# One chunk of depthwise-convolution taps as diagonal products on TensorE, and modulation units moved between the pointwise chunks

## The chip, the cores and the metric

The kernel runs on one core of a Trainium2 chip. The metric is the device time in microseconds (us) of one execution, as the median over runs. One execution of each kernel is also recorded by the hardware profiler; the times and rows below come from that one.

## The reference

The reference is one step of a two-layer diffusion trunk over 512 sample tokens (a grid of 8 rows of 64) and 128 prompt tokens, D = 1024, everything in float32. Layer 0 mixes tokens with a Conformer convolution, layer 1 with a Mamba-2 scan; each is followed by a mixture of 16 experts. What matters here is the first mixer and the modulation vectors:

```
def ada_mod(cvec, w, b):
    m = jax.nn.silu(cvec) @ w + b                 # w is 1024 x 6144 in each layer
    return jnp.split(m[..., None, :], 6, axis=-1)
...
    u = h @ pw1_w + pw1_b                         # 1024 -> 2048
    a, g = jnp.split(u, 2, axis=-1)
    u = a * jax.nn.sigmoid(g)
...
    v = depthwise_conv2d(grid, dw_w, dw_b, kh, kw)   # 31 taps along a row, per channel
    v = jax.nn.silu(layer_norm(v, ln_g, ln_b))
    return v @ pw2_w + pw2_b
```

## The kernel before

Features lie on the 128 partitions in 8 chunks of 128; 640 tokens (512 sample, 128 prompt) lie along the free axis. Weights come from memory as one stream of "units" of 2 MB (`w_stream`), into a ring of R = 3 slots. SyncE issues the loads strictly in the order of the stream: `load(u)` waits until unit u-3, which held the same slot, is used up, and no later load is issued before it. `U_ADA` and `U_PW1` say which unit numbers carry modulation weights (12 units for each layer) and which the first pointwise product (4 units, two chunks of output each). Before, layer 0's modulation units are 0-3, 6, 7, 9, 10, 12-15, layer 1's are 16-27, and the pointwise units are 4, 5, 8, 11.

Each engine's program is written by hand, and waits on semaphores.

- TensorE: `ada_mm(L, u)` multiplies one modulation unit into a row (16 matmuls of 512 columns, 32 weights wide each), ScalarE copies the row out (`ada_row`), `ada_tr(L, u)` turns it into columns (4 small products), and ScalarE adds the bias (`ada_bias`). `pw1(c)` makes chunk c: 2 halves of 8 pairs of matmuls (512 and 128 columns). ScalarE takes its two halves out of PSUM (`pw1_evac`): the linear half into the padded buffer `upad`, the gate half with a sigmoid into `sig`.
- VectorE multiplies the two (`glu`), and then makes all 31 taps of a chunk as a chain of multiply-adds over 640 elements (L1309), the chunks grouped as `CONV_DVE` says: 0, then 1 and 2, then 3 and 4, then 5, 6 and 7.
- Then TensorE, behind all 24 modulation units and `gates(0)` (which spreads the gate vector over partitions, L444), sums the eight convolved chunks for the mean (L495 and L496); VectorE subtracts it (L1318, L1320), TensorE sums the squares, VectorE and ScalarE normalise, and the second pointwise product and layer norm follow, one behind the other.

TensorE's order around the change, before: four pointwise chunks, units 4 and 5 of layer 0's modulation, chunks 4 and 5, units 6 and 7, chunks 6 and 7, and then all the rest of the modulation in one run (`for u in range(8, 12)` and `for u in range(12)`).

Of the kernel before, what the change touches and what calls it, by code (L numbers as in the profile page):

```python
# [11 lines left out]
ACT = mybir.ActivationFunctionType  # L12
AX = mybir.AxisListType

P = 128
# [4 lines left out]
TOK = NT * P  # L20
SAMPLE = NS * P
# [3 lines left out]
TAPS = 31  # L25
HALO = TAPS // 2
GRID_W = 64
# [14 lines left out]
NB = 4  # L42
HALVES = 12

CONV_DVE = ((0,), (1, 2), (3, 4), (5, 6, 7))
CONV_ORDER = [c for cs in CONV_DVE for c in cs]


U_ADA = (tuple(range(0, 4)) + (6, 7, 9, 10) + tuple(range(12, 16)), tuple(range(16, 28)))
U_PW1 = (4, 5, 8, 11)  # L50
U_PW2 = 28
U_MOE0 = 30
U_SSD = U_MOE0 + 6 * EXPERTS
# [47 lines left out]
def build(nc, w_stream, x_in, params, consts, router, w_dt, ln_rows, pw2_b, ssd_rows, state_in, y_out, state_out,  # L101
          h_rows, z_rows):
    ctx = ExitStack()
    with ctx:
# [6 lines left out]
        bank = [ctx.enter_context(nc.psum_tensor(f"bank{i}", [P, 512], F32)) for i in range(8)]  # L111
# [46 lines left out]
        upad = take("conv", KC, ROWS, PITCH)  # L158
        v = take("conv", KC, TOK)
        sig = take("conv", KC, TOK)  # L160
        csil = take("conv", KC, 32)
        sq = take("conv", 2, TOK)
        rstd = take("conv", TOK)
# [82 lines left out]
        ident = cst[:, C_ID:C_ID + P]  # L246
# [5 lines left out]
        def par_v(name, *shape):  # L252
# [13 lines left out]
        landed = [sem(f"slot_landed{i}") for i in range(R)]  # L266
        gathered = [sem(f"gathered{i}") for i in range(2)]
        x_back = [sem(f"x_back{t}") for t in range(NT)]
        names = """wo_high wo_low yT_low lgT_ready logits_tr pool_step csil_zero x_loaded par_loaded cst_loaded wr_loaded ln_loaded pwb_loaded ssdp_loaded state_loaded
            dve_step act_step adab_ready cond_ready ada_mm mrow_ready ada_tr mT_ready  # L270
            hT_tr hTs_ready hTp_ready gate_mm gate_ready upad_zero pw1_done glu_a glu_sig conv_ready mean_mm centered
            sq_ready var_mm var_ready rstd_ready normed v_ready f_mm f_added ln_stat ln_normed ln_scaled x_ready
# [99 lines left out]
        def _(pe):  # L372
# [18 lines left out]
            def ada_tr(L, u):  # L391

                pe.wait_ge(s["mrow_ready"], 12 * L + u + 1)
                if 12 * L + u >= 2:
                    pe.wait_ge(s["mT_ready"], 4 * (12 * L + u - 1))
                for i in range(4):
                    ins = pe.matmul(bank[6 + u % 2][:, 2 * i:2 * i + 2], mrow[:, u % 2, i * P:(i + 1) * P], fold,
                                    start=True, stop=True)
                ins.then_inc(s["ada_tr"], 1)

            def pw1(c):

                for part in range(2):
                    i = 2 * c + part
                    w = unit_wait(U_PW1[c // 2], 0)
                    if i >= 2:
                        pe.wait_ge(s["glu_a"], i - 1)
                    o = 256 * part + P * (c % 2)
                    for k in range(KC):
                        lw = w[:, k, o:o + P]  # L410
                        pe.matmul(bank[i % 2][:, :], lw, hT[:, k, 0:SAMPLE], start=(k == 0), stop=(k == KC - 1))  # L411
                        ins = pe.matmul(bank[2 + i % 2][:, 0:P], lw, hT[:, k, SAMPLE:TOK],
                                        start=(k == 0), stop=(k == KC - 1))
                    ins.then_inc(s["pw1_done"], 1)

            def build_hT(b, behind=None):

                if b == 0:
                    pe.wait_ge(s["x_loaded"], 16)
                else:  # L420
                    pe.wait_ge(s["x_ready"], 5 * b)
                for k in range(KC):
                    if k >= 2:
                        pe.wait_ge(s["hTs_ready"], 8 * b + k - 1)
                        pe.wait_ge(s["hTp_ready"], 8 * b + k - 1)
                    for t in range(NT):
# [37 lines left out]
            ada_tr(0, 3)  # L464
            build_hT(0)
            hT_whole(0)
            for c in range(4):
                pw1(c)
            ada_mm(0, 4)
            ada_mm(0, 5)  # L470
            ada_tr(0, 4)
            pw1(4)
            ada_tr(0, 5)
            pw1(5)
            ada_mm(0, 6)
            ada_mm(0, 7)
            ada_tr(0, 6)
            pw1(6)
            ada_tr(0, 7)
            pw1(7)  # L480
            for u in range(8, 12):
                ada_mm(0, u)
                if u > 8:
                    ada_tr(0, u - 1)
            ada_tr(0, 11)
            for u in range(12):
                ada_mm(1, u)
                if u:
                    ada_tr(1, u - 1)
            ada_tr(1, 11)  # L490
            gates(0)
            pe.wait_ge(s["glu_a"], 16)
            for i, k in enumerate(CONV_ORDER):
                pe.wait_ge(s["conv_ready"], i + 1)
                pe.matmul(bank[0][:, :], mean_w, v[:, k, 0:SAMPLE], start=(i == 0), stop=(i == KC - 1))  # L495
                ins = pe.matmul(bank[2][:, 0:P], mean_w, v[:, k, SAMPLE:TOK], start=(i == 0), stop=(i == KC - 1))  # L496
            ins.then_inc(s["mean_mm"], 1)
# [326 lines left out]
        def _(act):  # L824
# [10 lines left out]
            def ada_bias(L, u):  # L835

                act.wait_ge(s["ada_tr"], 12 * L + u + 1)
                if L == 0 and u == 0:
                    act.wait_ge(s["adab_ready"], 4)
                for i in range(4):  # L840
                    c = 4 * u + i
                    A(mT[:, L, c, :], bank[6 + u % 2][:, 2 * i:2 * i + 2], ACT.Identity,
                      bias=ada_bT[:, 48 * L + c:48 * L + c + 1]).then_inc(s["mT_ready"], 1)

            def pw1_evac(c):

                for part in range(2):
# [11 lines left out]
                    else:  # L859
# [2 lines left out]
                        step.sync()  # L862
                        A(sig[:, c, SAMPLE:TOK], b[:, 0:P], ACT.Sigmoid, bias=bias).then_inc(s["glu_a"], 1)

            def hT_evac(b):
                L, sh = b // 2, shift_part(b)
                act.wait_ge(s["mT_ready"], 48 * L + (16 if b == 0 else 48))
                for k in range(KC):
                    act.wait_ge(s["hT_tr"], 8 * b + k + 1)
                    A(hT[:, k, 0:SAMPLE], bank[k % 2][:, :], ACT.Identity, bias=mT[:, L, sh + k, 0:1],  # L870
                      scale=mT[:, L, sh + 8 + k, 0:1]).then_inc(s["hTs_ready"], 1)
# [29 lines left out]
            ada_bias(0, 3)  # L901
            hT_evac(0)
            act.wait_ge(s["upad_zero"], 1)
            for c in range(4):
                pw1_evac(c)
            ada_row(0, 4)
            ada_row(0, 5)
            ada_bias(0, 4)
            pw1_evac(4)
            ada_bias(0, 5)  # L910
            pw1_evac(5)
            ada_row(0, 6)
            ada_row(0, 7)
            ada_bias(0, 6)
            pw1_evac(6)
            ada_bias(0, 7)
            pw1_evac(7)
            for u in range(8, 12):
                ada_row(0, u)
                if u > 8:  # L920
                    ada_bias(0, u - 1)
            ada_bias(0, 11)
            for u in range(12):
                ada_row(1, u)
                if u:
                    ada_bias(1, u - 1)
            ada_bias(1, 11)
            gate_evac(0)
            for k in range(KC):
# [308 lines left out]
        def _(dve):  # L1238
            V = nc.vector
# [56 lines left out]
            hT_evac(0)  # L1296

            for chunks in CONV_DVE:
                for c in chunks:
                    glu(c, V, step, s["glu_sig"], CONV_ORDER.index(c) + 1)  # L1300
                for k in range(TAPS):
                    for j, c in enumerate(chunks):
                        out, shifted = taps(c)
                        if k == 0:
                            step(V.tensor_scalar(out, shifted(0), dw_w[:, c, 0:1], dw_b[:, c:c + 1], ALU.mult, ALU.add))
                            continue

                        step.sync(len(chunks) - 1 - (j if k == TAPS - 1 else 0))
                        ins = V.scalar_tensor_tensor(out, shifted(k), dw_w[:, c, k:k + 1], out, ALU.mult, ALU.add)  # L1309
                        if k < TAPS - 1:  # L1310
                            step(ins)
                        else:
                            ins.then_inc(s["conv_ready"], 1)

            dve.wait_ge(s["conv_ready"], len(CONV_ORDER))
            dve.wait_ge(s["mean_mm"], 1)
            for k in range(KC):
                step(V.tensor_tensor(v[:, k, 0:SAMPLE], v[:, k, 0:SAMPLE], bank[0][:, :], ALU.subtract))  # L1318
# [414 lines left out]
```

## Time and profile before

| | us |
|---|---|
| median of 3 runs | 2589.69 |
| lowest, highest | 2585.35, 2592.8 |
| the profiled execution, its own time | 2587.83 |
| its span | 2586.0 |
| span from the start to VectorE's first subtraction of the mean | 303.7 |
| TensorE busy, whole span | 2248.2 (87%) |
| VectorE busy, whole span | 1902.3 (74%) |
| ScalarE busy, whole span | 1115.2 (43%) |

The span is what the trace covers; the 1.83 us between it and the execution's own time lie around it. The first mixer takes about a sixth of the span. Busy shares over the whole span mix its stages with the expert stages, so the stretch up to 304 us is read by itself.

### The profile page before, as it was taken

To read this page: it belongs to the slowest core of one execution; us is meant where nothing else is said; L and a number is where in the kernel's file an instruction comes from. 1 tells how busy PE (TensorE), PEld (TensorE's weight loads), DVE (VectorE), ACT (ScalarE), POOL (GpSimd) and SP (SyncE) were. 2 spreads that over 40 slices of the span, in tenths; PEclk is the share of its full clock that TensorE was granted. 3 is DMA by queue.
4 is the path that set the end of the run, shared out by engine and by line. 5 is a ranking of instruction groups with operands and counts; after the bars stand their busy time and mean duration, and the time that the engine had idled before them with its cause. 6 is when DMAs were issued, how large, how long until landed. Compare 5 with 4: busy or idle time off the path is not lost. (4 is left out here: it accounts for less than half of the span.)

```text
span 2586.0 us, 25919 instructions
## 1 busy us (share of the span) xinstructions
PE 2248.2 (87%) x10234; PEld 1421.7 (55%) x10234; DVE 1902.3 (74%) x2138; ACT 1115.2 (43%) x1161; POOL 496.2 (19%) x302
## 2 busy tenths in 40 slices
PE   6998797799999999499899899899837999999992
PEld 3553434466666666358557567457524666666661
DVE  1898624888898889455746747747868899988893
ACT  2112313566666667322212212212226667666672
POOL 1000003101111111404205205205331111111113
PEclk8998799899999999798999899999978999999996
DMA  7237503799999999410110120110126999999992
GB/s 298 102 126 309 244 33 130 262 366 373 370 370 365 368 362 360 141 49 1 41 74 17 41 73 17 41 74 33 41 89 257 369 369 370 379 363 367 353 373 107
DMA packets 48072, 548.16 MB, mean 212 GB/s; under 512 B 5840, under 2 KB 5856, under 8 KB 16848
## 3 DMA queue, kind: packets, MB, share of 16 engines
q1 hardware_dynamic: 36864, 506.18, 50.6%
q0 software_dynamic: 11088, 40.33, 5.5%
q8 instruction: 82, 1.34, 0.2%
q14 instruction: 38, 0.31, 0.0%
HBM read 520.80 MB, written 25.69 MB: 211 GB/s over the span
## 5 line engine op out<-in xcount | busy, mean ns | idle before, releaser
L1347 DVE TENSOR_TENSOR w_l<-ring,w_h 128x2048 fp32r<-128x2048 f32 x384 | 869.5, 2287 | 65.2 <-ACT w_h L949 62.5
L949 ACT ACTIVATE w_h<-ring 128x2048 fp32r<-128x2048 f32 x384 | 732.5, 1916 | 325.3 <-PE bank L531 163.2
L529 PE MATMUL bank<-w_h,xin_h 128*80 128x512 f32 x1024 | 407.6, 398 | 4.1 <-DVE xin_l L1367 2.8
L530 PE MATMUL bank<-w_l,xin_h 128*80 128x512 f32 x1024 | 403.6, 394 | 0.0
L531 PE MATMUL bank<-w_h,xin_l 128*80 128x512 f32 x1024 | 400.4, 391 | 0.0
L1120 POOL DMA_INDIRECT z_rows<-hT,slot_i x32 | 100.4, 3137 | 985.3 <-DVE hT L1378 985.3
L529 PE MATMUL bank<-w_h,hidT_h 128*80 128x512 f32 x512 | 207.7, 406 | 34.2 <-DVE hidT_l L1361 33.9
L529 PEld LDWEIGHTS bank<-w_h,xin_h 128*80 128x80 f32 x1024 | 151.9, 148 | 95.6 <-DVE xin_l L1367 12.6
L530 PE MATMUL bank<-w_l,hidT_h 128*80 128x512 f32 x512 | 202.9, 396 | 0.0
L531 PE MATMUL bank<-w_h,hidT_l 128*80 128x512 f32 x512 | 202.4, 395 | 0.0
L531 PEld LDWEIGHTS bank<-w_h,xin_l 128*80 128x80 f32 x1024 | 152.0, 148 | 85.7 <-issue 0.7
L640 PE MATMUL bank<-hT,ring 128*128 128x512 f32 x384 | 196.9, 594 | 2.3 <-DVE scr L1644 2.3
L1309 DVE SCALAR_TENSOR_TENSOR scr<-scr,par 128x640 f32<-128x640 f32 x240 | 194.0, 882 | 1.1
L530 PEld LDWEIGHTS bank<-w_l,xin_h 128*80 128x80 f32 x1024 | 152.1, 149 | 77.1 <-issue 0.7
L1207 POOL TENSOR_TENSOR scr<-cst,scr 128x512 f32<-128x512 f32 x80 | 97.7, 1245 | 330.3 <-ACT scr L1041 262.0
L661 PE MATMUL bank<-ring,hT 128*128 128x512 f32 x320 | 149.7, 594 | 0.0
L411 PE MATMUL bank<-hT,ring 128*128 128x512 f32 x256 | 135.7, 613 | 8.6 <-DMA ring<-w_stream 7.8
L1157 POOL TENSOR_TENSOR X<-X,ln_gb 128x1024 f32<-128x1024 f32 x16 | 40.0, 2498 | 453.6 <-ACT X L888 453.6
L641 PEld LDWEIGHTS bank<-hT,ring 128*128 128x128 f32 x384 | 73.0, 190 | 91.8 <-issue 91.8
L529 PEld LDWEIGHTS bank<-w_h,hidT_h 128*80 128x80 f32 x512 | 76.6, 150 | 84.7 <-DVE hidT_l L1361 49.1
L1024 ACT ACTIVATE scr<-bank 128x512 f32<-128x512 f32 x24 | 14.4, 598 | 231.6 <-PE bank L641 146.4
L1082 ACT ACTIVATE scr<-bank 128x512 f32<-128x512 f32 x80 | 47.0, 598 | 147.5 <-PE bank L722 147.4
(230 smaller groups left out, 3292.9 us busy)
## 6 DMA issues: line engine op xcount, KB each, us to landing
ring<-w_stream SPq DMA_DIRECT2D x234, 2048.0 KB, 9.8
z_rows<-X POOLq DMA_DIRECT2D x10, 512.0 KB, 8.9
h_rows<-scr POOLq DMA_DIRECT2D x10, 512.0 KB, 3.9
X<-z_rows SPq DMA_DIRECT2D x10, 512.0 KB, 5.8
ln_gb<-ln_rows POOLq DMA_DIRECT2D x4, 1024.0 KB, 6.7
ring<-w_stream SPq DMA_DIRECT2D x4, 1024.0 KB, 5.1
X<-x_in SPq DMA_DIRECT2D x1, 2560.0 KB, 25.6
y_out<-X SPq DMA_DIRECT2D x5, 512.0 KB, 2.6
```

The source lines that it names most:

```text
L411: pe.matmul(bank[i % 2][:, :], lw, hT[:, k, 0:SAMPLE], start=(k == 0), stop=(k == KC - 1))
L529: pe.matmul(out[0:SLOTS, :], ah[:, c, :], wh[:, k, :], start=(first and k == 0), stop=False)
L530: pe.matmul(out[0:SLOTS, :], ah[:, c, :], wl[:, k, :], start=False, stop=False)
L531: ins = pe.matmul(out[0:SLOTS, :], al[:, c, :], wh[:, k, :], start=False, stop=(last and k == 3))
L640: pe.matmul(bank[i % 2][:, :], w[:, k, c0:c0 + P], hT[:, k, 0:SAMPLE], start=(k == 0), stop=(k == KC - 1))
L641: ins = pe.matmul(bank[2 + i % 2][:, 0:P], w[:, k, c0:c0 + P], hT[:, k, SAMPLE:TOK], start=(k == 0), stop=(k == KC - 1))
L661: ins = pe.matmul(bank[(0, 6, 7, 0, 1)[t]][:, :], hT[:, k, t * P:(t + 1) * P], w[:, k, :], start=(k == 0), stop=(k == KC - 1))
L949: A(w_h[m % NB][:, :, :], src, ACT.Copy).then_inc(s["high_ready"], 1)
L1120: pool.indirect_dma_start(z_rows, bass.IndirectOffsetOnAxis(ap=slot_i[0:SLOTS, E % 16:E % 16 + 1], axis=0), out_sb[E % 2][0:SLOTS, :], Non ...
L1207: nc.gpsimd.tensor_tensor(aM[:, 2 * (n % 2) + dr, :].rearrange("p (h k) -> p h k", k=P), (m_gt if dr == 0 else m_lt).rearrange("p (h k) -> ...
L1309: ins = V.scalar_tensor_tensor(out, shifted(k), dw_w[:, c, k:k + 1], out, ALU.mult, ALU.add)
L1347: V.tensor_tensor(w_l[m % NB][:, :, :], src, w_h[m % NB][:, :, :].bitcast(F32), ALU.subtract)\
```

## The change

Chunk 6 leaves VectorE. Its gate (`glu`) stays there, and signals a semaphore of its own. Its 31 taps become products on TensorE: ScalarE writes the identity scaled by the tap's weights into one of NDIAG = 4 buffers (`diags`), and TensorE multiplies that diagonal by the shifted columns of `upad` and sums all taps in PSUM (`conv_taps`), the centre tap first since it covers the whole row, the others cut at the row's edges for the sample tokens. ScalarE takes the sum out with the bias (`conv_evac`). The taps are cut into five groups (6, 6, 6, 6, 7), and between them stand units 3 to 6 of layer 1's modulation.

The stream's order is changed too. The pointwise units are now 4, 5, 10, 15; chunk 3 stands behind modulation units 4 and 5 of layer 0, chunks 4 and 5 behind units 6 and 7, and chunks 6 and 7 behind units 8 to 11.

```
-CONV_DVE = ((0,), (1, 2), (3, 4), (5, 6, 7))
+CONV_DVE = ((0,), (1, 2), (3, 4), (5, 7))
+CONV_PE = 6
+NDIAG = 4
+TAP_ORDER = [HALO] + [k for k in range(TAPS) if k != HALO]
-U_ADA = (tuple(range(0, 4)) + (6, 7, 9, 10) + tuple(range(12, 16)), tuple(range(16, 28)))
-U_PW1 = (4, 5, 8, 11)
+U_ADA = (tuple(range(0, 4)) + (6, 7, 8, 9, 11, 12, 13, 14), tuple(range(16, 28)))
+U_PW1 = (4, 5, 10, 15)
...
+            def conv_taps(c, first, last):
+                pe.wait_ge(s["glu_sig_pe"], 1)
+                pe.wait_ge(s["glu_a"], 16)
+                out = bank[1][:, :].rearrange("p (r w) -> p r w", w=GRID_W)
+                out_p = bank[3][:, 0:P].rearrange("p (r w) -> p r w", w=GRID_W)
+                for i in range(first, last):
+                    k = TAP_ORDER[i]
+                    pe.wait_ge(s["diag_ready"], i + 1)
+                    lo, hi = max(0, HALO - k), min(GRID_W, GRID_W + HALO - k)
+                    pe.matmul(out[:, :, lo:hi], diag[:, i % NDIAG, :], upad[:, c, 0:8, k + lo:k + hi],
+                              start=(i == 0), stop=(i == TAPS - 1), skip_group_check=True)
+                    pe.matmul(out_p, diag[:, i % NDIAG, :], upad[:, c, 8:10, k:k + GRID_W],
+                              start=(i == 0), stop=(i == TAPS - 1)).then_inc(s["tap_mm"], 1)
...
(TensorE's order)
-            for c in range(4):
+            for c in range(3):
                 pw1(c)
             ada_mm(0, 4)
             ada_mm(0, 5)
             ada_tr(0, 4)
-            pw1(4)
+            pw1(3)
             ada_tr(0, 5)
-            pw1(5)
             ada_mm(0, 6)
             ada_mm(0, 7)
             ada_tr(0, 6)
-            pw1(6)
+            pw1(4)
             ada_tr(0, 7)
-            pw1(7)
+            pw1(5)
             for u in range(8, 12):
                 ada_mm(0, u)
                 if u > 8:
                     ada_tr(0, u - 1)
+            pw1(6)
             ada_tr(0, 11)
-            for u in range(12):
+            pw1(7)
+            ada_mm(1, 0)
+            ada_mm(1, 1)
+            ada_tr(1, 0)
+            ada_mm(1, 2)
+            ada_tr(1, 1)
+            for n in range(4):
+                conv_taps(CONV_PE, 6 * n, 6 * n + 6)
+                ada_tr(1, 2 + n)
+                ada_mm(1, 3 + n)
+            conv_taps(CONV_PE, 24, TAPS)
+            for u in range(7, 12):
+                ada_tr(1, u - 1)
                 ada_mm(1, u)
-                if u:
-                    ada_tr(1, u - 1)
             ada_tr(1, 11)
             gates(0)
...
(ScalarE; its order follows TensorE's, with conv_evac behind ada_bias(1, 6))
+            def diags(c, first, last):
+                for i in range(first, last):
+                    k = TAP_ORDER[i]
+                    if i >= NDIAG:
+                        act.wait_ge(s["tap_mm"], i - NDIAG + 1)
+                    A(diag[:, i % NDIAG, :], ident, ACT.Copy, scale=dw_w[:, c, k:k + 1]).then_inc(s["diag_ready"], 1)
...
(VectorE)
             for chunks in CONV_DVE:
+                if chunks == CONV_DVE[-1]:
+                    glu(CONV_PE, V, step, s["glu_sig_pe"], 1)
                 for c in chunks:
```

TensorE's order behind the fourth pointwise chunk (chunk 3). Names: `bank<-hT,ring` is `pw1`, `bank<-ring,scr` is `ada_mm`, `bank<-cst,scr 128x2` is `ada_tr`. Before:

```order
L412 MATMUL bank<-hT,ring 128x128
L387 MATMUL bank<-ring,scr 32x512 [waits mrow_ready,slot_landed0]
L387 MATMUL bank<-ring,scr 32x512 x7
L387 MATMUL bank<-ring,scr 32x512 [waits mrow_ready,slot_landed1]
L387 MATMUL bank<-ring,scr 32x512 x7
L397 MATMUL bank<-cst,scr 128x2 [waits mT_ready,mrow_ready]
L397 MATMUL bank<-cst,scr 128x2 x3
L411 MATMUL bank<-hT,ring 128x512 [waits glu_a,slot_landed2]
```

and of the changed kernel, at the same place:

```order
L416 MATMUL bank<-hT,ring 128x128
L401 MATMUL bank<-cst,scr 128x2 [waits mT_ready,mrow_ready]
L401 MATMUL bank<-cst,scr 128x2 x3
L391 MATMUL bank<-ring,scr 32x512 [waits mrow_ready,slot_landed2]
L391 MATMUL bank<-ring,scr 32x512 x7
L391 MATMUL bank<-ring,scr 32x512 [waits mrow_ready,slot_landed0]
L391 MATMUL bank<-ring,scr 32x512 x7
L401 MATMUL bank<-cst,scr 128x2 [waits mT_ready,mrow_ready]
L401 MATMUL bank<-cst,scr 128x2 x3
L415 MATMUL bank<-hT,ring 128x512 [waits glu_a,slot_landed1]
```

Before, what follows chunk 3 reads the two slots that chunk 3 did not use, and only then a pointwise chunk reads slot 2 again. Now the unit that follows chunk 3 directly is in slot 2 itself.

TensorE's order in the run of layer 1's modulation, before (the names are the same):

```order
L387 MATMUL bank<-ring,scr 32x512 [waits mrow_ready,slot_landed1]
L387 MATMUL bank<-ring,scr 32x512 x7
L387 MATMUL bank<-ring,scr 32x512 [waits mrow_ready,slot_landed2]
L387 MATMUL bank<-ring,scr 32x512 x7
L397 MATMUL bank<-cst,scr 128x2 [waits mT_ready,mrow_ready]
L397 MATMUL bank<-cst,scr 128x2 x3
L387 MATMUL bank<-ring,scr 32x512 [waits mrow_ready,slot_landed0]
L387 MATMUL bank<-ring,scr 32x512 x7
```

and of the changed kernel, at the border of two groups of taps (L430 and L432):

```order
L430 MATMUL bank<-scr 128x8x56 [waits diag_ready]
L432 MATMUL bank<-scr 128x128
L401 MATMUL bank<-cst,scr 128x2 [waits mT_ready,mrow_ready]
L401 MATMUL bank<-cst,scr 128x2 x3
L391 MATMUL bank<-ring,scr 32x512 [waits mrow_ready,slot_landed1]
L391 MATMUL bank<-ring,scr 32x512 x7
L430 MATMUL bank<-scr 128x8x55 [waits diag_ready,glu_a,glu_sig_pe]
L432 MATMUL bank<-scr 128x128
```

The small products now stand ahead of the unit's matmuls, and the next group of taps directly behind them. ScalarE's order at the same border, of the changed kernel (L864 is `ada_row`, L902 `diags`, L873 `ada_bias`):

```order
L864 ACTIVATE scr<-bank 128x512 [waits ada_tr,ada_mm]
L902 ACTIVATE scr<-cst,par 128x128 [waits tap_mm] x6
L873 ACTIVATE mT<-bank,par 128x2 [waits ada_tr]
L873 ACTIVATE mT<-bank,par 128x2 x3
L864 ACTIVATE scr<-bank 128x512 [waits ada_tr,ada_mm]
```

The diagonals of a group stand behind the row copy of the unit ahead of it; before, ScalarE had only the rows and biases here.

## Rows read from the trace of the kernel before

**Rows 1.** Windows: busy us (x instructions) of each engine by stretch, clock, DMA.
```profile
core 0: us, PE busy (x) PEld busy (x) DVE busy (x) ACT busy (x) POOL busy (x), PEclk, DMA share, GB/s
47.60:116.90 69.30, 69.29 (x256) 38.70 (x256) 45.05 (x60) 9.38 (x19) 0.00 (x0) 1.00 0.09 31
116.90:162.90 46.00, 42.45 (x178) 23.20 (x177) 45.86 (x62) 7.11 (x20) 0.00 (x0) 0.93 0.34 137
162.90:210.30 47.40, 43.18 (x179) 23.55 (x177) 41.38 (x56) 7.11 (x20) 0.00 (x0) 0.93 0.33 134
223.00:288.70 65.70, 52.92 (x320) 23.00 (x320) 63.08 (x80) 17.61 (x69) 0.00 (x0) 0.74 1.01 428
303.70:335.00 31.30, 15.59 (x41) 7.80 (x42) 18.20 (x28) 17.08 (x20) 0.00 (x0) 0.73 0.00 1
```
**Rows 2.** Timeline of VectorE: start, us, instruction, [idle before <-releaser].
```profile
154.35 47.85 DVE L1309 SCALAR_TENSOR_TENSOR scr<-scr,par 128x640 f32<-128x640 f32 x60
...
214.36 71.72 DVE L1309 SCALAR_TENSOR_TENSOR scr<-scr,par 128x640 f32<-128x640 f32 x90
303.72 0.69 DVE L1318 TENSOR_TENSOR scr<-scr,bank 128x512 f32<-128x512 f32 x1 [17.64 <-PE bank L496]
```
**Rows 3.** Timeline of TensorE, the last of the modulation and the mean.
```profile
273.72 1.92 PE L387 MATMUL bank<-ring,scr 128*32 128x512 f32 x16
275.57 1.05 PE L397 MATMUL bank<-cst,scr 128*128 128x2 f32 x8
...
283.18 3.62 PE L387 MATMUL bank<-ring,scr 128*32 128x512 f32 x16 [1.98 <-DMA ring<-w_stream]
286.73 1.95 PE L397 MATMUL bank<-cst,scr 128*128 128x2 f32 x16
289.49 5.47 PE L444 MATMUL bank<-cst,mT 128*128 128x128 f32 x32 [0.81 <-ACT mT L842]
294.79 1.02 PE L495 MATMUL bank<-scr,cst 128*128 128x512 f32 x2
...
303.23 0.38 PE L496 MATMUL bank<-scr,cst 128*128 128x128 f32 x2
```
**Rows 4.** Line L349, loads of units 8 to 10: issue and time to landing.
```profile
L349 SPq DMA_DIRECT2D ring<-w_stream x3: 328/328/328, 117.1 to 120.7; - x3
DMA to landing us min/median/max: 8.0/11.1/14.2
```
**Rows 5.** Line L349, loads of units 14 to 16.
```profile
L349 SPq DMA_DIRECT2D ring<-w_stream x3: 328/328/328, 210.4 to 214.0; - x3
DMA to landing us min/median/max: 7.7/10.7/13.9
```
**Rows 6.** Timeline of TensorE between chunks 3 and 4.
```profile
117.03 3.64 PE L387 MATMUL bank<-ring,scr 128*32 128x512 f32 x32
120.60 1.05 PE L397 MATMUL bank<-cst,scr 128*128 128x2 f32 x8
125.21 2.08 PE L411 MATMUL bank<-hT,ring 128*128 128x512 f32 x2 [3.55 <-DMA ring<-w_stream]
```
**Rows 7.** Windows behind that wait (columns as in rows 1).
```profile
126.00:128.00 2.00, 2.00 (x5) 1.10 (x4) 2.00 (x4) 0.00 (x0) 0.00 (x0) 0.50 0.96 410
130.00:132.00 2.00, 2.00 (x9) 1.21 (x8) 2.00 (x4) 0.00 (x0) 0.00 (x0) 1.00 0.99 426
```
**Rows 8.** Lines of the stretch 47.6 to 116.9: busy us, mean ns, idle before.
```profile
L411 PE MATMUL bank<-hT,ring 128*128 128x512 f32 x128 | 65.6, 594 | 0.9 <-ACT hT L870 0.9
L412 PEld LDWEIGHTS bank<-hT,ring 128*128 128x128 f32 x128 | 24.3, 190 | 30.6 <-issue 30.6
```
**Rows 9.** Lines of ScalarE by form, 40 to 300 us.
```profile
L833 ACT ACTIVATE scr<-bank 128x512 f32<-128x512 f32 x20 | 11.9, 597 | 52.2 <-PE bank L387 52.2
L863 ACT ACTIVATE scr<-bank,par 128x128 f32<-128x128 f32 x8 | 2.9, 367 | 0.3
```
**Rows 10.** Timeline of VectorE, the gate of chunk 7.
```profile
211.62 0.69 DVE L297 TENSOR_TENSOR scr<-scr 128x512 f32<-128x512 f32 x1 [7.08 <-ACT scr L863]
```

More of the change, by code:

```diff
@@ L160, in build @@
         sig = take("conv", KC, TOK)
+        diag = take("conv", NDIAG, P)
         csil = take("conv", KC, 32)
@@ L268, in build @@
         x_back = [sem(f"x_back{t}") for t in range(NT)]
-        names = """wo_high wo_low yT_low lgT_ready logits_tr pool_step csil_zero x_loaded par_loaded cst_loaded wr_loaded ln_loaded pwb_loaded ssdp_loaded state_loaded
+        names = """wo_high wo_low yT_low lgT_ready logits_tr pool_step glu_sig_pe conv_pe diag_ready tap_mm csil_zero x_loaded par_loaded cst_loaded wr_loaded ln_loaded pwb_loaded ssdp_loaded state_loaded
             dve_step act_step adab_ready cond_ready ada_mm mrow_ready ada_tr mT_ready
@@ L484, in _ @@
                     ada_tr(0, u - 1)
+            pw1(6)
             ada_tr(0, 11)
-            for u in range(12):
+            pw1(7)
[11 more added lines that the diff above has]
+                ada_tr(1, u - 1)
                 ada_mm(1, u)
-                if u:
-                    ada_tr(1, u - 1)
             ada_tr(1, 11)
             gates(0)
-            pe.wait_ge(s["glu_a"], 16)
-            for i, k in enumerate(CONV_ORDER):
-                pe.wait_ge(s["conv_ready"], i + 1)
+            for i, k in enumerate(CONV_ORDER[:5] + [CONV_PE] + CONV_ORDER[5:]):
+                if k in CONV_ORDER:
+                    pe.wait_ge(s["conv_ready"], CONV_ORDER.index(k) + 1)
+                else:
+                    pe.wait_ge(s["conv_pe"], 1)
                 pe.matmul(bank[0][:, :], mean_w, v[:, k, 0:SAMPLE], start=(i == 0), stop=(i == KC - 1))
@@ L863, in pw1_evac, with conv_evac @@
                         A(sig[:, c, SAMPLE:TOK], b[:, 0:P], ACT.Sigmoid, bias=bias).then_inc(s["glu_a"], 1)
+            def diags(c, first, last):
[4 more added lines that the diff above has]
+                    A(diag[:, i % NDIAG, :], ident, ACT.Copy, scale=dw_w[:, c, k:k + 1]).then_inc(s["diag_ready"], 1)
+            def conv_evac(c):
+                act.wait_ge(s["tap_mm"], TAPS)
+                bias = dw_b[:, c:c + 1]
+                step(A(v[:, c, 0:SAMPLE], bank[1][:, :], ACT.Identity, bias=bias))
+                step.sync()
+                A(v[:, c, SAMPLE:TOK], bank[3][:, 0:P], ACT.Identity, bias=bias).then_inc(s["conv_pe"], 1)
             def hT_evac(b):
@@ L903, in _ @@
             act.wait_ge(s["upad_zero"], 1)
-            for c in range(4):
+            for c in range(3):
                 pw1_evac(c)
@@ L908, in _ @@
             ada_bias(0, 4)
-            pw1_evac(4)
+            pw1_evac(3)
             ada_bias(0, 5)
-            pw1_evac(5)
             ada_row(0, 6)
@@ L914, in _ @@
             ada_bias(0, 6)
-            pw1_evac(6)
+            pw1_evac(4)
             ada_bias(0, 7)
-            pw1_evac(7)
+            pw1_evac(5)
             for u in range(8, 12):
@@ L921, in _ @@
                     ada_bias(0, u - 1)
+            pw1_evac(6)
             ada_bias(0, 11)
-            for u in range(12):
+            pw1_evac(7)
+            ada_row(1, 0)
+            ada_row(1, 1)
+            ada_bias(1, 0)
+            ada_row(1, 2)
+            ada_bias(1, 1)
+            for n in range(4):
+                diags(CONV_PE, 6 * n, 6 * n + 6)
+                ada_bias(1, 2 + n)
+                ada_row(1, 3 + n)
+            diags(CONV_PE, 24, TAPS)
+            for u in range(7, 12):
+                ada_bias(1, u - 1)
+                if u == 7:
+                    conv_evac(CONV_PE)
                 ada_row(1, u)
-                if u:
-                    ada_bias(1, u - 1)
             ada_bias(1, 11)
@@ L1315, in _ @@
             dve.wait_ge(s["conv_ready"], len(CONV_ORDER))
+            dve.wait_ge(s["conv_pe"], 1)
             dve.wait_ge(s["mean_mm"], 1)
```

## The prediction

> **What bounds the kernel now.** I first cut the stretch of the first mixer into windows [rows 1]. From 47.6 to 116.9 us TensorE is busy all the time at the full clock (1.00, 2.4 GHz). From 223.0 to 288.7 the DMA share is 1.01 at 428 GB/s, while TensorE is busy 52.9 of 65.7 us at a mean clock of 0.74: there the weight stream is the bound, a unit of 2.1 MB each 4.9 us. Behind 303.7 the DMA share is 0.00, and VectorE, ScalarE and TensorE work in turns: a chain that starts with the mean and does not depend on the stream.
>
> Then I read who is waited for where the stages meet. VectorE ends its last taps at 214.36 + 71.72 = 286.1 and then waits 17.64 us, for TensorE [rows 2]. TensorE in that time ends modulation unit 27 (286.8), its small products (288.7), the gates (289.5 on), and the eight pairs of the mean (294.8 to 303.6) [rows 3]. So what sets the end of the stage is TensorE's own program behind the weight stream; VectorE has 17.6 us of slack. All later work follows the mean, so I take the time at which VectorE starts to subtract it (303.7) as the stage's end and move the rest of the span by the same amount.
>
> **The price list.** A pointwise chunk is 16 pairs; 64 matmuls of 512 columns take 69.3 us [rows 1, 8] (128 records, two for a matmul), so a pair of 512 and 128 columns takes 1.083 us, 1.69 ns for a column, and a chunk 17.3 us. A modulation unit takes 1.86 us at full clock and 3.6 at half, its small products 0.95 and 1.9 [rows 3]. A load lands 7.7 to 8.0 us after its issue, and 4.9 us behind the load ahead if that is later: loads 8 to 10, issued from 117.1 to 120.7, landed at 125.1, 130.1 and 134.9; 14 to 16 at 218.1, 223.0 and 227.9 [rows 4, 5]. After TensorE has stood 3.55 us the clock is 0.50 (1.2 GHz), and it is 1.00 again from 130 on [rows 6, 7]; chunk 4 took 19.4 us there, 2.1 more than a warm one (the stretch 116.9 to 162.9: two chunks 34.6, two units 3.7, two small products 1.9, the wait 3.55, and 2.1 for the clock are 45.9 of 46.0).
>
> **The change, step by step.**
>
> The first three chunks are as before, to 99.6. Units 4 and 5 with one set of small products take 4.8, to 104.4 (as before at 117.0 to 121.7 [rows 6]), and chunk 3 ends at 121.7.
>
> Behind it the stream order costs. SyncE's load 8 waits for chunk 3 in both kernels. Before, TensorE had 4.8 us of modulation ready meanwhile and stood 3.55 us. Now only one set of small products (0.95) is ready; load 8 is issued at 121.8 and lands at 129.8, loads 9 and 10 behind it at 134.7 and 139.6. TensorE stands from 122.7 to 129.8. Unit 8 at half clock to 133.4, a wait to 134.7, unit 9 to 138.4, small products at half clock to 140.3, by which time unit 10 is there; chunk 4 with its 2.1 to 159.7, small products, chunk 5 to 177.9 (before: 162.9).
>
> Then units 11 and 12 are there (3.6 + 0.95, to 182.6). Load 13 could be issued only when chunk 5 was done, and lands at 186.0: a wait of 3.4, a slow unit to 189.5, slow small products to 191.3; unit 14 (landed 190.9) to 194.5, small products to 195.9, unit 15 landed at 195.8. Chunk 6 with a part of the clock's cost ends at 214.8, small products, chunk 7 at 233.1. Before it was 210.3: plus 22.8 us, of which four units and four sets of small products that stood behind are 11.2, and waits and clock are the rest.
>
> From 233.1 on TensorE has 12 units (22.3), 12 sets of small products (11.4) and the taps. The taps are 31 pairs, but the sample part is cut at the edges: 31 x 64 less 240 columns, in 8 rows, are 13,952, and 31 x 128 prompt columns are 3,968, together 17,920 columns at 1.69 ns: 30.3 us. No row shows strided moving operands with a new diagonal each time; the bounds are 30.3 by columns, 33.6 if every tap cost a whole pair, 60.6 at half clock. I take 30.3, as the pairs of rows 8 are the same instruction with new weights for every pair. To this come the waits: load 18 is issued when chunk 7 is done (its slot) and lands at 241.2, TensorE stands from 238.1: 3.1, and the clock behind it about 5 (a slow unit 1.7, small products 0.9, half the first group of taps 2.5). Ahead of each group of taps ScalarE must first copy the row (0.60) and write a diagonal (0.37 at most [rows 9]), with hand-overs 1.2 us of standing, five times: 6.0. Within a group four buffers at 0.37 each against 0.98 us for a tap hide the diagonals. In the tail, units 7 to 11, small products follow directly on their own unit and wait for the row, 0.75 five times: 3.8 (before, the next unit's matmuls stood between). Unit 27 costs a wait of 1.5. The sum is 22.3 + 11.4 + 30.3 + 3.1 + 5.0 + 6.0 + 3.8 + 1.5 = 83.4, so the last small products end at 316.5; before they ended at 288.7. Gates and mean take the same 15.0 [rows 3]: 331.5, against 303.7.
>
> VectorE: the taps of chunk 6 go, 30 x 0.797 + 0.5 = 24.4 us (60 take 47.85 [rows 2]). But its last group needs the gate of chunk 7, and so chunk 7 of the pointwise product, for which it already waited 7.1 us before [rows 10]. That comes 22.8 later: gate at 234.6, taps of two chunks 49.4, end at 285.4, where it was 286.1. VectorE ends no earlier, and then waits 46 us instead of 17.6. ScalarE's added 31 diagonals (11 us at most) and the two evacuations lie in its idle time, except for the hand-overs counted above.
>
> The difference is 331.5 - 303.7 = +27.8 us; I round the two-sided doubt about hand-overs to +27. Against the profiled execution, 2586.0 + 27 + 1.8 (around the span) = 2615. The median of the runs shown lies 1.9 above that execution's own time of 2587.8, so I predict 2616 as median, slower by 1.0%.
>
> A rule of the Trainium skill speaks against the taps. The rows: in the pointwise stretch each pair has new weights, the load records of L412 have a mean of 190 ns, and yet TensorE is busy 69.29 of 69.30 us at 1.69 ns for a column [rows 1, 8]; 640 columns in four passes at 2.4 GHz are 1.067 of the 1.083 us. "TensorE: Matmul & The Clock Gate", Part 3 "The mechanism", says that weight loads overlap with running matmuls only where the row group differs, which here it never does; Part 2 "LDWEIGHTS" prices one at 128 columns by 1.2 GHz, 0.107 us. By the page's price four loads a tap would add an estimated 13 us. By that rule the row disagrees, since nothing of the loads is left to see in a pair.
>
> **The rivals.**
>
> - Weight loads not hidden. As a mechanism of this kernel: each tap's loads wait for its diagonal, and for the matmuls ahead, so 31 x 4 x 0.19 us [rows 8] come on top, 23.6: 2640. For it: each tap waits for a semaphore, which no pair in the pointwise chunk does. Against: the diagonals are ready up to three taps ahead, and rows 8. (The rule above would be this rival at 2629.)
> - Half clock through the taps. The clock fell to 0.74 in the mean from 223 to 288.7 [rows 1], where TensorE was busy 81% of the time. If the standing of 1.2 us at each group is enough, half to all of the taps take double: +15 to +30, 2631 to 2645. Against: a group is 6 to 7 us of dense work, 88% busy with the units.
> - Not slower: the waits at units 8 to 10, 13 and 18 don't arise. If loads 8 to 10 land before TensorE asks (unit 8 by 122.7, unit 10 by 127.3), chunk 7 ends near 210 + 11, and no stretch runs cold. Those items are worth 15 at unit 8, 8 at unit 13 and 8 at unit 18: 331.5 - 31 = 300.5, a time of 2584 to 2590, no change. It decides at SyncE's issue of load 8: ahead of 115. Against: load 8 waits for the slot of unit 5, which chunk 3 reads to its end, and that ends later relative to the need than before.
> - Faster, VectorE as the bound: the mean waits for the three-chunk group, and 24.4 us go: 2563. For it: VectorE is busy 63.1 of 65.7 us in that stretch. Against: the 17.64 us it waits for TensorE [rows 2].
>
> **How the numbers follow.** Forecast 0.80 (2616, its own range 2606 to 2628); loads not hidden 0.04; half clock 0.07; no change 0.06; faster 0.03. What a measurement of this kernel can tell from no change is about 0.3%, 8 us. Slower by more is 0.80 + 0.04 + 0.07 = 0.91, within 0.06, faster 0.03. The range: below, 10 us of waits that I counted and that may overlap (hand-overs, the unit 18 item), and 2 for the scatter of medians: 2604; above, up to the first of the half-clock cases: 2632. That leaves out less than 2 in 10.
>
> **What the profile after would show.** Right: TensorE stands some 7 us between chunk 3 and unit 8 of the stream; chunk 7 ends near 233; about 30 us of taps at clock 1.00; VectorE's last taps end at 285 to 286 and it then waits about 46 us for the mean; its first subtraction is near 331; everything behind it has its old length. Wrong: VectorE's wait for the mean shorter than 30 us, a chunk 7 that ends before 225, or taps that take more than 36 us. The forecast as a whole falls if the stage behind the mean is not a rigid chain, that is, if it gets shorter when it starts later.

## The result and the profile after

| | before | changed |
|---|---|---|
| median | 2589.07 us (4 runs) | 2621.96 us (4 runs) |
| lowest, highest | 2585.35, 2592.8 | 2615.9, 2629.85 |
| profiled execution, its span | 2587.83, 2586.0 | 2615.9, 2614.1 |
| VectorE's first subtraction of the mean | 303.7 | 331.6 |

The ratio is 1.0129, 95% interval 1.0094 to 1.0163: slower, where 2616 (2604 to 2632) was forecast. The span grew by 28.1 us. The stage up to the mean grew by 27.9; what follows took 2282.3 us before and 2282.5 after. (In the rows below a matmul leaves two records, so `ada_mm` with x16 is 8 matmuls.)

VectorE's timeline of the changed kernel (start, us, instruction, idle before it) shows where the chunk that left it went:

```profile
163.72 0.69 DVE L301 TENSOR_TENSOR scr<-scr 128x512 f32<-128x512 f32 x1 [9.73 <-ACT scr L894]
...
236.94 0.70 DVE L301 TENSOR_TENSOR scr<-scr 128x512 f32<-128x512 f32 x1 [15.83 <-ACT scr L894]
...
239.15 47.83 DVE L1370 SCALAR_TENSOR_TENSOR scr<-scr,par 128x640 f32<-128x640 f32 x60
331.58 0.69 DVE L1380 TENSOR_TENSOR scr<-scr,bank 128x512 f32<-128x512 f32 x1 [44.60 <-PE bank L527]
```

The last taps end at 287.0, against 286.1 [rows 2]: two chunks instead of three, but started 24.8 us later, since the gate of chunk 7 comes later (15.83 us of waiting where there were 7.08 [rows 10]). Then VectorE waits 44.6 us for TensorE instead of 17.6.

TensorE's timeline of the changed kernel, between chunk 3 and chunk 4, answers to [rows 6]:

```profile
123.49 0.95 PE L401 MATMUL bank<-cst,scr 128*128 128x2 f32 x8
131.34 3.21 PE L391 MATMUL bank<-ring,scr 128*32 128x512 f32 x16 [6.90 <-DMA ring<-w_stream]
136.24 1.92 PE L391 MATMUL bank<-ring,scr 128*32 128x512 f32 x16 [1.68 <-DMA ring<-w_stream]
138.09 1.05 PE L401 MATMUL bank<-cst,scr 128*128 128x2 f32 x8
142.30 2.08 PE L415 MATMUL bank<-hT,ring 128*128 128x512 f32 x2 [3.15 <-DMA ring<-w_stream]
```

Three waits for the stream where there was one. And behind chunk 7, in the same view, the unit that waits for chunk 7's slot, then the taps, then the tail:

```profile
243.56 3.42 PE L391 MATMUL bank<-ring,scr 128*32 128x512 f32 x16 [3.29 <-DMA ring<-w_stream]
246.91 1.05 PE L401 MATMUL bank<-cst,scr 128*128 128x2 f32 x8
249.15 1.21 PE L430 MATMUL bank<-scr 128*128 128x512 f32 x2 [1.19 <-ACT scr L902]
...
260.47 0.97 PE L430 MATMUL bank<-scr 128*128 128x432 f32 x2 [1.10 <-ACT scr L902]
...
297.38 0.95 PE L401 MATMUL bank<-cst,scr 128*128 128x2 f32 x8
298.27 1.92 PE L391 MATMUL bank<-ring,scr 128*32 128x512 f32 x16
300.91 1.05 PE L401 MATMUL bank<-cst,scr 128*128 128x2 f32 x8 [0.72 <-ACT scr L864]
...
317.32 5.47 PE L463 MATMUL bank<-cst,mT 128*128 128x128 f32 x32 [0.81 <-ACT mT L873]
```

The last row answers to the gates' row in [rows 3], 27.8 us later. Each group of taps starts behind 1.1 to 1.2 us of waiting for a diagonal (L902), each small product of the tail behind 0.72 for the row copy (L864). From 297.4 on no row waits for the stream any more.

The windows of the changed kernel (columns as in rows 1):

```profile
233.20:316.00 82.80, 70.34 (x420) 37.41 (x418) 49.97 (x65) 27.31 (x91) 0.00 (x0) 0.96 0.70 275
331.70:363.00 31.30, 15.73 (x44) 8.08 (x45) 18.07 (x28) 17.08 (x20) 0.00 (x0) 0.78 0.00 1
```

Before, the corresponding stretch had the DMA queues at 1.01 and 428 GB/s with TensorE 81% busy at clock 0.74 [rows 1]. Now the stream is at 0.70 and TensorE 85% busy at 0.96. The bound has moved from the stream to TensorE. The second row, a stretch of the same 31.3 us behind the mean, holds the same work as before: VectorE 18.07 for 18.20 us, ScalarE 17.08 for 17.08 [rows 1].

### The profile page after: what moved, and what is told of

It reads as the page before. It is cut to its first block and busy times, and to the rows that moved or that the text cites. A ratio compares the mean times of both kernels' runs of the same rounds, so it can differ in the third digit from the quotient of the medians.

```text
span 2614.1 us, 26173 instructions
## 1 busy us (share of the span) xinstructions
PE 2282.8 (87%) x10358; PEld 1450.7 (55%) x10358; DVE 1877.8 (72%) x2107; ACT 1127.2 (43%) x1194; POOL 490.7 (19%) x302
## 5 line engine op out<-in xcount | busy, mean ns | idle before, releaser
L1370 DVE SCALAR_TENSOR_TENSOR scr<-scr,par 128x640 f32<-128x640 f32 x210 | 170.1, 877 | 1.1
```

## The experiments

Each kernel was traced once. "Hand-over" means a wait of TensorE for ScalarE (a row copied, a diagonal written), "the tail" the last five modulation units, 7 to 11, and what follows them up to the mean.

The medians scatter as much as some of the effects in question, so I read two things of each run: the ratio to the runs of the kernel before beside it, and in the trace the length of the stage, from the first matmul of the pointwise product (which starts at 46.1 to 50.3 us in these traces, with no link to the edits) to VectorE's first subtraction of the mean.

| kernel | median us | ratio, 95% interval | stage us | VectorE's taps end | waits for the mean |
|---|---|---|---|---|---|
| before | 2589 | 1 | 256.1 | 286.1 | 17.6 |
| changed | 2622.0 | 1.0129 (1.0094 to 1.0163) | 282.1 | 287.0 | 44.6 |
| order only | 2598.7 | 1.0040 (1.0018 to 1.0061) | 264.1 | 307.2 | 4.3 |
| taps only | 2614.8 | 1.0096 (1.0074 to 1.0117) | 279.7 | 263.9 | 65.6 |
| one tap on VectorE | 2586.2 | 1.0003 (0.9983 to 1.0023) | 255.1 | 262.8 | 41.8 |
| one tap on TensorE | 2596.2 | 1.0024 (1.0001 to 1.0047) | 259.6 | 284.8 | 24.3 |
| hand-overs covered | 2610.6 | 1.0087 (1.0055 to 1.0119) | 277.6 | 281.2 | 42.4 |
| changed, gates late | 2607.3 | 1.0076 (1.0046 to 1.0106) | 274.2 | 281.9 | 38.5 |
| before, gates late | 2586.0 | 0.9982 (0.9960 to 1.0005) | 249.7 | 286.1 | 11.3 |
| mean early | 2573.9 | 0.9939 (0.9918 to 0.9960) | 243.3 | 285.4 | 5.2 |
| taps spread | 2580.7 | 0.9960 (0.9941 to 0.9979) | 248.3 | 263.3 | 34.6 |
| pointwise first | 2574.9 | 0.9926 (0.9904 to 0.9948) | 237.6 | 281.7 | 6.2 |

The stage has a scatter of its own. Up to the gate of chunk 7, TensorE's program is the same in the six kernels with the old order of the stream (the last row of the table has a third order); from the first pointwise matmul to VectorE's gate of chunk 7 they take 163.3 to 164.1 us. Of the five with the new order, four take 185.1 to 185.6 and the changed kernel takes 187.4. So about 2 us of the changed kernel's 282.1 are scatter, and differences to it are also read from that gate on. In the ten other kernels the median's ratio and the stage move together, within 3 us; for the changed kernel the ratio says 33 us and the stage 26.

**The two halves of the change, one at a time.** The order alone, on the kernel before:

```
-U_ADA = (tuple(range(0, 4)) + (6, 7, 9, 10) + tuple(range(12, 16)), tuple(range(16, 28)))
-U_PW1 = (4, 5, 8, 11)
+U_ADA = (tuple(range(0, 4)) + (6, 7, 8, 9, 11, 12, 13, 14), tuple(range(16, 28)))
+U_PW1 = (4, 5, 10, 15)
(and TensorE's and ScalarE's order of the first 12 units and the chunks as in the change)
```

> The kernel before with the new order of the stream and of the pointwise chunks, and no taps on TensorE: VectorE keeps all eight chunks. My theory (the end is set by the later of TensorE's program behind the stream and VectorE's last group): chunk 7 ends at 233 to 236 us instead of 210; the last 10 units are stream-bound, unit 27 lands near 286, gates would be done near 296; but VectorE's group of three chunks can start only near 236 and ends near 309, so the mean is ready near 311: +8 us, 2597. Rival, the stream order is free and the taps are the whole cost: 2589. Rival, the 22.8 us by which chunk 7 is later go through to the end: 2612.

Measured: ratio 1.0040, stage 8.0 us longer. VectorE's timeline of this run:

```profile
214.96 0.69 DVE L297 TENSOR_TENSOR scr<-scr 128x512 f32<-128x512 f32 x1 [4.35 <-ACT scr L864]
...
232.80 0.69 DVE L297 TENSOR_TENSOR scr<-scr 128x512 f32<-128x512 f32 x1 [16.72 <-ACT scr L864]
...
235.53 71.71 DVE L1311 SCALAR_TENSOR_TENSOR scr<-scr,par 128x640 f32<-128x640 f32 x90
311.53 0.69 DVE L1320 TENSOR_TENSOR scr<-scr,bank 128x512 f32<-128x512 f32 x1 [4.28 <-PE bank L497]
```

Here VectorE is the one that ends last: the gate ahead of its three chunks starts at 232.8, their taps end at 307.2, and TensorE waits for them. Of the 21 us by which that gate is late, 8 reach the end. This is as my theory had it (+8 us); both rivals miss.

The taps alone, the changed kernel with the old order:

```
-U_ADA = (tuple(range(0, 4)) + (6, 7, 8, 9, 11, 12, 13, 14), tuple(range(16, 28)))
-U_PW1 = (4, 5, 10, 15)
+U_ADA = (tuple(range(0, 4)) + (6, 7, 9, 10) + tuple(range(12, 16)), tuple(range(16, 28)))
+U_PW1 = (4, 5, 8, 11)
(and the old order of the first 12 units and the chunks)
```

> The changed kernel with the old order of the stream and of the pointwise chunks: only the taps of chunk 6 are on TensorE. My theory: chunk 7 ends at 210 as before, unit 18 is multiplied at 239 instead of 242, and from there the program is that of the changed kernel: the mean is ready near 327, +23 us, 2612. Rival, the order is the main cost (22.8 us at chunk 7) and the taps fill TensorE's waits for the stream: 2592 or less.

Measured: ratio 1.0096, stage 23.6 us longer than before and 2.4 shorter than with the whole change. TensorE's timeline of this run between 230 and 247 us:

```profile
230.24 3.17 PE L391 MATMUL bank<-ring,scr 128*32 128x512 f32 x16 [1.10 <-DMA ring<-w_stream]
236.34 2.45 PE L391 MATMUL bank<-ring,scr 128*32 128x512 f32 x16 [2.92 <-DMA ring<-w_stream]
...
241.24 3.48 PE L391 MATMUL bank<-ring,scr 128*32 128x512 f32 x16 [0.66 <-DMA ring<-w_stream]
...
246.90 1.15 PE L430 MATMUL bank<-scr 128*128 128x512 f32 x2 [1.19 <-ACT scr L901]
```

The taps start at 246.9 here and at 249.2 in the changed kernel, although the gate of chunk 7 starts 23 us earlier: with the old order four more units stand between chunk 7 and the taps, and TensorE waits for the stream at them. The late chunk 7 is mostly work moved, not added. Of the 2.4 us, 2.0 are the changed kernel's surplus ahead of the gate (187.4 for 185.4), so the traces show next to nothing that the order adds to the taps.

**Which engine's load counts.** In the kernel before, 30 of the 31 taps of chunk 6 are left out on VectorE and made nowhere:

```
+                if chunks == CONV_DVE[-1]:
+                    glu(6, V, step, s["glu_sig"], 6)
+                    out, shifted = taps(6)
+                    V.tensor_scalar(out, shifted(0), dw_w[:, 6, 0:1], dw_b[:, 6:7], ALU.mult, ALU.add)\
+                     .then_inc(s["conv_ready"], 1)
(CONV_DVE's last group is (5, 7))
```

> The kernel before, with 30 of the 31 taps of chunk 6 left out on VectorE and made nowhere else: what VectorE's relief is worth by itself. My theory: VectorE ends near 262 and waits 42 us instead of 17.6; the mean is ready at 303.7 as before: 2589, no change. Rival, VectorE is the bound: 24 us less, 2565.

```profile
214.94 47.83 DVE L1314 SCALAR_TENSOR_TENSOR scr<-scr,par 128x640 f32<-128x640 f32 x60
304.60 0.69 DVE L1323 TENSOR_TENSOR scr<-scr,bank 128x512 f32<-128x512 f32 x1 [41.82 <-PE bank L496]
```

In VectorE's timeline of this run the taps end at 262.8, 23.3 us earlier, and the wait grows by 24.2. The ratio is 1.0003. What VectorE is relieved of is worth nothing in this kernel; with that the rival of VectorE as the bound (24 us less) falls.

The counterpart is the changed kernel with 30 of chunk 6's taps left out on TensorE and made nowhere else.

```
+PT = 1
-                for i in range(first, last):
+                for i in range(first, min(last, PT)):
```

> The changed kernel, with 30 of the 31 taps of chunk 6 left out on TensorE (one diagonal, one pair of products). My theory: behind chunk 7 the last units are stream-bound, the last small products end near 291, the mean is ready near 306: 24 us below the changed kernel, 2592, so the taps on TensorE are nearly the whole cost. Rival, the late chunk 7 sets the end through VectorE's last group: no more than 5 us below the changed kernel, 2612 or more.

```profile
309.11 0.69 DVE L1381 TENSOR_TENSOR scr<-scr,bank 128x512 f32<-128x512 f32 x1 [24.30 <-PE bank L528]
```

Measured: ratio 1.0024 (1.0001 to 1.0047), stage 22.5 us below the changed kernel, 20.3 from the gate of chunk 7 on. With the old order the 31 taps cost 23.6 (the run before the last), so 30 some 22.5. The two agree within about 2 us: the taps cost nearly the same with either order. The rival that the late chunk 7 sets the end through VectorE is out: VectorE waits 24.3 us for TensorE here too.

**The terms inside TensorE's path.** Hand-overs covered, on the changed kernel:

```
(ScalarE)
+            diags(CONV_PE, 0, NDIAG)
             for n in range(4):
-                diags(CONV_PE, 6 * n, 6 * n + 6)
+                diags(CONV_PE, 6 * n + NDIAG, 6 * n + 6 + NDIAG)
...
(TensorE, the tail)
             for u in range(7, 12):
-                ada_tr(1, u - 1)
                 ada_mm(1, u)
+                ada_tr(1, u - 1)
```

> The changed kernel with the hand-overs covered: ScalarE writes the first four diagonals of the next group of taps before it waits for the unit between them, and in the tail each unit's small products stand behind the next unit's matmuls. My theory: 4 waits of 1.1 us and 5 of 0.72 go: 7 to 8 us below the changed kernel. Rival, the stream takes over (unit 27 lands later than TensorE can use it): 3 us or less.

TensorE's timeline of this run, all the rows with a wait between 245 and 315 us, and the last small products:

```profile
297.09 1.92 PE L391 MATMUL bank<-ring,scr 128*32 128x512 f32 x16 [1.15 <-DMA ring<-w_stream]
...
301.99 2.97 PE L391 MATMUL bank<-ring,scr 128*32 128x512 f32 x16 [1.99 <-DMA ring<-w_stream]
304.89 3.57 PE L401 MATMUL bank<-cst,scr 128*128 128x2 f32 x16
309.27 5.58 PE L463 MATMUL bank<-cst,mT 128*128 128x128 f32 x32 [0.81 <-ACT mT L873]
```

All nine hand-overs are gone (4.4 + 3.6 = 8.0 us). In their place come 3.1 us of waits for the stream, a unit at 2.97 us instead of 1.92, and the last two sets of small products at 3.57 instead of 1.9. That leaves 2.1 or so, and 2.1 is what the trace shows from the last gate's evacuation on (93.0 against 95.1). The stage is 4.5 us shorter, but the other 2.4 lie ahead of chunk 7's gate, where the two kernels are the same. So the rival holds (3 us or less) and my 7 to 8 do not: the waits were there, but the stream is only a few us behind. The medians are 11 us apart, with intervals that overlap.

The gates moved behind the sums of squares, where TensorE waits for the normalised chunks anyway, in the changed kernel and, with the same edit, in the kernel before:

```
             ada_tr(1, 11)
-            gates(0)
...
+            gates(0)
             pe.wait_ge(s["v_ready"], 8)
...
+                    if i == 4:
+                        pe.wait_ge(s["gate_ready"], 4)
(ScalarE's gate_evac(0) moves behind its SiLUs)
```

> The changed kernel with the gates moved in the same way. My theory: TensorE's path to the mean is the bound there too, 5.4 us below the changed kernel. Rival: no change.

> The kernel before with the gates' products moved behind the sums of squares, where TensorE waits 14 us for the normalised chunks, and their evacuation behind ScalarE's SiLUs. My theory: 5.4 us come off TensorE's path to the mean: 2584. Rival, VectorE or the stream ends the stage: no change, 2589.

Changed kernel: stage 7.9 us shorter (6.1 from the last gate's evacuation on), ratio 1.0076. Before: stage 6.4 us shorter, ratio 0.9982, an interval that touches 1. In both TensorE still ends the stage (VectorE waits 38.5 and 11.3 us for it). The gates in their new place, in TensorE's timeline of the second:

```profile
309.78 3.74 PE L444 MATMUL bank<-cst,mT 128*128 128x128 f32 x32
323.81 9.03 PE L514 MATMUL bank<-ring,scr 128*128 128x512 f32 x16 [10.29 <-ACT scr L937]
```

There they take 3.74 us and the wait behind them is still 10.29, so they are free.

**What the taps can do at best, and a kernel that beats both.** The gates moved, the mean's products of the first five chunks between layer 1's units, and the last small products behind the mean, on the kernel before:

```
(in the loop over layer 1's units; mean(i) makes the pair of sums of one chunk)
+                if 1 <= u <= 5:
+                    mean(u - 1)
+            for i in range(5, KC):
+                ins = mean(i)
             ins.then_inc(s["mean_mm"], 1)
+            ada_tr(1, 11)
```

> The kernel before with the gates moved as in the run beside it, the mean's products of the first five chunks put between layer 1's modulation units, and the last unit's small products behind the mean. My theory: they fit in TensorE's waits for the stream, and the mean is ready near 291 instead of 303.7: 12 to 13 us off, 2577, with VectorE waiting only 5 us. Rival, they push the modulation units back one for one: 5 us off as with the gates alone.

Measured: ratio 0.9939, stage 12.8 us shorter. TensorE's timeline of its end:

```profile
282.60 3.56 PE L387 MATMUL bank<-ring,scr 128*32 128x512 f32 x16 [1.99 <-DMA ring<-w_stream]
286.09 1.07 PE L397 MATMUL bank<-cst,scr 128*128 128x2 f32 x8
287.02 1.10 PE L489 MATMUL bank<-scr,cst 128*128 128x512 f32 x2
...
290.35 0.95 PE L397 MATMUL bank<-cst,scr 128*128 128x2 f32 x8
```

The last unit starts at 282.6, as at 283.2 before [rows 3]: the five pairs of the mean went into waits for the stream, as my theory had it.

The same with chunk 6 on TensorE, its taps spread two by two over the 16 units behind chunk 7:

```
+            for n in range(16):
+                ada_mm(*UNITS16[n])
+                if n:
+                    ada_tr(*UNITS16[n - 1])
+                conv_taps(CONV_PE, 2 * n, min(TAPS, 2 * n + 2))
+                if 9 <= n <= 13:
+                    mean(n - 9)
```

> The taps of chunk 6 on TensorE at their best place: the old order of the stream, two taps behind each of the 16 modulation units that follow chunk 7, where TensorE waits for the stream, and gates and mean moved as in the run with the mean early. My theory: TensorE needs 16 x 2.8 + 30.3 + 5.4 = 81 us from 210, against 78 us of the stream, so nearly all the taps go into its waits, but none of VectorE's 24 us comes back: the mean is ready near 295, 2578 to 2582, no better than the same kernel without the change of chunk 6 (2574). Rival, the taps still cost their 30 us: 2600. Rival, the relief of VectorE now counts, since TensorE's own tail is short: below 2570.

The windows of this run and, second, of the kernel with the mean early:

```profile
211.00:240.00 29.00, 28.78 (x186) 14.66 (x186) 26.63 (x36) 13.54 (x43) 0.00 (x0) 1.00 0.94 388
240.00:296.00 56.00, 56.00 (x346) 29.50 (x345) 23.34 (x30) 20.83 (x69) 0.00 (x0) 1.00 1.00 409
```

```profile
223.00:283.00 60.00, 48.04 (x312) 21.50 (x304) 60.00 (x77) 15.83 (x60) 0.00 (x0) 0.83 1.00 427
```

With the taps spread TensorE is busy 84.8 of 85 us at a granted clock of 1.00, and the taps cost 5.0 us of stage (248.3 against 243.3) instead of 23.6. (The intervals of the two ratios, 0.9941 to 0.9979 and 0.9918 to 0.9960, just overlap.) They fill the waits, and a TensorE that never stands multiplies its units at 1.92 us instead of up to 3.6. But VectorE then waits 34.6 us for it: the chunk on TensorE still buys nothing. The median is as forecast (2580.7 for 2578 to 2582), and both rivals miss.

Last, the stream in another order, with all chunks on VectorE:

```
+U_ADA = (tuple(range(0, 4)) + tuple(range(8, 16)), tuple(range(16, 28)))
+U_PW1 = (4, 5, 6, 7)
...
+            for c in range(8):
                 pw1(c)
...
+            for u in range(4, 12):
                 ada_mm(0, u)
+                if u > 4:
                     ada_tr(0, u - 1)
             ada_tr(0, 11)
(on the kernel with the mean early)
```

> The kernel with the mean early and all chunks on VectorE, with the stream in another order: the four pointwise units are 4 to 7, TensorE makes the eight chunks one behind the other, and all modulation units but the first four follow. My theory (the stage ends with the later of the stream and VectorE, and TensorE must not stand ahead of a pointwise chunk): chunk 7 ends at 186 instead of 210, unit 10 lands near 194 and unit 27 near 277, VectorE runs without a break from 101 and ends at 278; the mean is ready near 283, 8 us below the run with the mean early, 2566. Rival, the stream loses more at the start (only two units are loaded until chunk 7 ends) than it gains: 2574 or more.

Measured: stage 237.6, 5.7 us below the mean early where 8 were forecast, and the shortest of all; ratio 0.9926 (0.9904 to 0.9948). The median, 2574.9, misses my 2566 and lies where the rival put it (2574 or more). The stage does not bear the rival out, since it is shorter, but the times alone do not refute it. Against the kernel with the mean early (0.9939) the intervals overlap, so which of the two is faster is not settled by the times; both are faster than the kernel before and than the changed kernel. TensorE's timeline of this run shows the last unit:

```profile
281.61 1.92 PE L387 MATMUL bank<-ring,scr 128*32 128x512 f32 x16 [0.95 <-DMA ring<-w_stream]
283.46 1.05 PE L397 MATMUL bank<-cst,scr 128*128 128x2 f32 x8
284.37 1.10 PE L477 MATMUL bank<-scr,cst 128*128 128x512 f32 x2
```

Its first pointwise matmul started at 50.3, 3.0 us later than in the other (47.3); without that late start the unit would stand near 278.6, for 277 forecast.

## Why the prediction was right

Right in direction and mechanism, and in size: 2616 for 2622, and for the profiled execution 2615 for 2615.9. That the second is so close is partly luck, as the points show:

- *VectorE has slack, so its relief is worth nothing.* Shown: one tap on VectorE, ratio 1.0003.
- *VectorE ends its taps where it did* (285.4 forecast): 287.0, and the wait is 44.6 for 46.
- *Chunk 7 ends at 233.1.* 233.7 if the start of the pointwise product is put at 47.6, where it was before; in this trace it started 1.9 us later, which is part of the 28.1 and not of the change. The waits at units 8 and 13 were 6.9 and 3.2 for 7.1 and 3.4. Two terms were wrong and cancelled: unit 9 and its small products ran at 1.92 and 1.05 us and not at half clock, and TensorE stood 3.15 us for chunk 4's unit, a wait that the sum puts at nothing (and 2.0 us for chunk 6's, likewise). Counted from the first pointwise matmul, the four other kernels with the new order had chunk 7 some 2 us sooner, so its time too is met by luck.
- *The taps take 30.3 us by columns plus 2.5 of cold clock.* The five groups took 7.42 + 6.01 + 6.44 + 6.19 + 6.57 = 32.6 from the timeline. Of the 2.3 above the columns 1.8 lie in the first group, the only one with slow rows; the other four lie 0.13 to 0.15 each above their columns, so that strided operands, cuts at the row's edges and a semaphore ahead of every tap cost next to nothing. The rival of unhidden weight loads (23.6 us) is out. With it goes what the Trainium skill says in "TensorE: Matmul & The Clock Gate", Part 3 "The mechanism", that loads overlap only where the row group differs, as far as these products go. The same section also lets a load into the "background weight buffer" be pulled ahead, which the prediction left out; these rows would fit it, but no run here shows the buffer.
- *Half clock through the taps*, the other rival, is out as well: from 256.6 to 297.4, with a wait of 1.10 us ahead of each of four groups, the granted clock was 1.00.
- *Hand-overs 6.0, tail 3.8.* 1.19 + 4 x 1.10 = 5.6, and 5 x 0.72 = 3.6.
- *Unit 27 costs a wait of 1.5, the clock 5.0.* Neither in full: no wait for the stream stands in the tail, and the clock cost 1.5 on one unit and about 1.8 on the taps. So the part from chunk 7 to the last small products was 80.9 us, not 83.4. The stage grew by 26.0, not 27.8, and by luck the late start of the pointwise product made up the rest. (The price of small products at half clock, 1.9, is right, but the row of [rows 3] with 1.95 holds two sets at full clock.)
- *The chain behind the mean is rigid.* 2282.3 and 2282.5 us. That these agree to 0.2 is luck too, since the same part takes 2273.7 to 2291.2 in seven kernels; what the traces show is that it did not get 26 us shorter by starting later.

What was wrong is the worth I gave to the stream's order. The third rival says that without the waits at units 8, 13 and 18 the stage would end at 300.5, no slower than before. The taps alone, with the old order and chunk 7 as early as before, refute it: ratio 1.0096. I counted those waits as if nothing else would take their place, but with the old order TensorE stands further back, at the stream (1.10, 2.92 and 0.66 us in the rows of that run). Of the stage's growth of 26.0 us, 23.6 come with the taps; of the 2.4 that the order adds to them, 2.0 are scatter ahead of the gate. On its own the order costs 8.0, through VectorE.

Not settled: the medians of the changed kernel lie apart (2615.9, 2617.9, 2626.0, 2629.9). Only the first has a trace, so it is open whether the 6 us between 2622 and 2616 are the change's or the scatter that the last section shows. For scatter speaks that in the ten other kernels median and stage agree within 3 us.

## What to carry to other kernels

An engine that is busy most of a stage may still have slack: look who waits for whom where the stage ends, and do not move work onto the engine that is waited for. If that engine has waits of its own earlier in the stage, put the moved work into them piece by piece (5 us for these taps) and not in blocks (23). Before moving heavy work, look for products on the last stretch that do not depend on what ends last: moving five of eight sums ahead, and the gates and the last small products behind, was worth 12.8 us here.

## What the runs showed of the hardware that was not expected

- A denser TensorE also gets faster: with the taps spread, the granted clock is 1.00 over 85 us, where the same modulation units without them ran at 0.83 with 80% busy. 30 us of taps cost 5.
- The part behind the stage, the same program in the seven kernels whose gates were not moved, took from 2273.7 us (one tap on VectorE) to 2291.2 (order only) in the traces, and single runs of the kernel before from 2575.9 to 2604.8 over all comparisons. That is nearly four times as wide as the first three runs let one think (2585 to 2593). What sets it is open. The stage's length in the trace is the steadier measure here: its part ahead of chunk 7's gate varied by 0.8 us in six traces with the old order and by 2.3 in five with the new.
- A diagonal written by ScalarE (128 x 128 with a scale for each partition) takes 0.40 us alone, and four in a row 1.28.
